# Issuing two expert tiles ahead of the last conditioning tile, and three without waiting for a gather

## The chip, the cores and the metric

The kernel runs on one core of one Trainium2 chip. The metric is the device time of one execution in microseconds (us). TensorE (PE), VectorE (DVE), ScalarE (ACT) and GpSimd (POOL) compute; SyncE (SP) issues nearly all loads. The transfers themselves run on the core's 16 DMA engines, whichever queue they come from.

## The reference

One step of a two-layer decoder trunk, in float32, for 256 prompt tokens and 8 sample tokens (264 in all), with a width of 1024. In short:

```
x += gate1 * GLA(adaLN(x));            x += gate2 * SwiGLU(adaLN(x))          # layer 0
new K, V from adaLN(x)
x += gate1 * stick_breaking(adaLN(x)); x += gate2 * experts(adaLN(x))         # layer 1
y = adaLN(x)

def experts(h):                        # top 2 of 8
    logits = h @ w_router + b_router
    gates  = softmax over the two largest logits, 0 elsewhere
    return sum_e gates[:, e] * ((silu(h @ gate_e) * (h @ up_e)) @ down_e)     # 1024 -> 3584 -> 1024
```

The shift, scale and gate of each adaLN come from `silu(c) @ ada_w + ada_b`; `c` is a vector per sequence.

## The kernel before, in words

Everything up to the router is computed from one stream of weight tiles (`STREAM`): 16 KB in each of 128 partitions, in a ring of three buffers (`ring`). SP issues the loads in the order of the stream. Ahead of each it waits until the tile that had the buffer before has been read out: a projection's tile when it has been split in a high and a low part, a conditioning tile (`ada`) when TensorE has multiplied it (`read_out`). The stream ends with the two tiles of `sb_out`, the attention's output projection, and `ada` 28 to 31, which hold the weights of the final adaLN.

The experts have a stream of their own, 24 tiles for each: 8 of the gate (1792 KB), 4 and 4 of the up projection (2048 and 1536 KB), 4 and 4 of the down projection (2048 and 1536 KB). They use a ring of six buffers (`E_RING`). Buffers 0 and 1 lie over `w_hi` and `w_lo`, which hold the split weights of the projections, so they are free when TensorE has used the last of these (`unit_used` at `NU`). Buffer 2 is a buffer of its own, and its tile already goes out ahead of `ada` 30. Buffers 3, 4 and 5 are the three buffers of the first ring; they come free when `ada` 29, 30 and 31 have been read. From tile 6 on, tile n is issued when TensorE has used tile n - 6 (`tile_used`, L609). The first position always holds expert 0; the others are put in an order by their numbers of tokens, three rounds of 32 tokens for some and two for the light ones (`ROUNDS_AT`), of which the second expert is one.

Which rows an expert takes is found at run time. After the attention, TensorE sums squares (L820), multiplies `ada` 28 and 29 (L773), computes the router's logits (L1204) and turns `h` to token order (L1198). ACT copies the turned `h` and stores it to DRAM on its own queue (`h_rows`, L1826). VectorE picks the top two, counts, and makes the row numbers of the first expert. GpSimd then gathers these rows from DRAM (`expert_rows(0)`, L713), when both the stores and the row numbers are there. TensorE meanwhile multiplies `ada` 30, then `ada` 31, finds the other experts' rows (L1231), turns three rows of conditioning (L1251) and turns `x` (`turn_x`, L1306); then it waits for the gather, turns the gathered rows (L1258) and starts on tile 0 of the first expert (L1269).

SP's last waits ahead of the expert tiles stand in this order: `kv_stored` (the new K and V are in DRAM; GpSimd issues these stores, L708), `unit_used`, tiles 0 and 1, then `expert_rows`, which is the landing of the first gather, and tiles 3 to 5 each behind the `read_out` of its buffer.

Of the kernel before, what the change touches and what calls it, by code (L numbers as in the profile page):

```python
# [38 lines left out]
RING = 3  # L39
# [11 lines left out]
E_RING = 6  # L51
# [55 lines left out]
LAST_IN = [max(n for n, s in enumerate(SLOT_AT) if s == slot) for slot in OLD_SLOTS]  # L107
# [4 lines left out]
DOWN_CHUNKS = (4, 4, 4, 4, 3, 3, 3, 3)  # L112
PER_E = UP_TILES + len(DOWN_CHUNKS)
EARLY_TILE = ("ada", 30)
ROWS_TURN_AT = 21
SPREAD_AT = (1, 3, 5)
PLACED_IN = {p: range(last, p) for last, p in zip([0] + LIGHT, LIGHT)}
# [7 lines left out]
NU = 4 * len(SPLIT)  # L125
# [19 lines left out]
def split_source(i):  # L145
    blocks = ADA_PARTS[PART_OF[i]]
    return len(blocks) > 1 and blocks[2] != blocks[0] + 2


def build(nc, A, O, cap=CAP):  # L150
# [3 lines left out]
    with ctx:  # L154
# [227 lines left out]
        S = {}  # L382
# [54 lines left out]
        e_loaded = new_loaded + [loaded[slot] for slot in OLD_SLOTS]  # L437
        E_LAND0 = [16 * 2, 16 * TT, 1] + [count[slot] for slot in OLD_SLOTS]

        def read_out(kind, i):  # L440

            if kind == "k_cache":
                return S["z_s_ready"], 2 * i + 2
            if kind == "v_cache":
                return S["opv_done"], STRIPS * (i + 1)
            if kind == "ada":
                return S["ada_done"], STRIPS * (i + 1)
            return S["lo_ready"], UNIT_AT[kind, i] + 4
# [14 lines left out]
        def chunks_of(kind, i):  # L463
            return min(KC, FFC - KC * (i % DOWN_ROWS)) if kind == "ffn_down" else 4
# [23 lines left out]
        def up_half(j):  # L488
            return (j - GATE_TILES) // HALF_TILES
# [10 lines left out]
        def ada_source(block):  # L500
            return ((A["ada_w"][block // 12], (block % 12) * 512) if block < 24 else
                    (A["kv_ada_w"], (block - 24) * 512) if block < 28 else (A["final_ada_w"], (block - 28) * 512))
# [11 lines left out]
        def cols8(tile, n=512):  # L514
            return tile[:, 0:KC * n].rearrange("p (k c) -> p k c", k=KC)

        def rows(w, lo, n, c0=0, c1=D):

            return w[lo:lo + n * P, c0:c1].rearrange("(k p) c -> p k c", p=P)


        @block.sync
        def _(eng):
            eng.dma_start(crow[0:1, :], A["c_prompt"]).then_inc(S["c_loaded"], 16)
            eng.dma_start(crow[1:NC9, :], A["c_sample"]).then_inc(S["c_loaded"], 16)
            up, down = A["moe_w_gate_up"][0], A["moe_w_down"][0]

            def load(j, expert):

                i = j % PER_E  # L530
                if i < GATE_TILES:
                    n, width = 1, FE // 4
                    src = up[expert, i * P:(i + 1) * P, 0:FE]
                elif i < UP_TILES:
                    lo, width = HALVES[up_half(i)]
                    n, k = 2, i % HALF_TILES * 2
                    c = FE + lo
                    src = up[expert, k * P:(k + n) * P, c:c + 4 * width]
                else:
                    n = DOWN_CHUNKS[i - UP_TILES]  # L540
                    lo = sum(DOWN_CHUNKS[:i - UP_TILES]) * P
                    width = OUT
                    src = down[expert, lo:lo + n * P, :]
                return (e_ring[j % E_RING][:, 0:n * 4 * width].rearrange("p (k c) -> p k c", k=n),
                        src.rearrange("(k p) c -> p k c" if i < UP_TILES else "(p k) c -> p k c", p=P))

            pages = {}
            for n, (kind, i) in enumerate(STREAM):
                if (kind, i) == EARLY_TILE:
                    eng.wait_ge(S["z_done"], SH // 2)  # L550
                    to, src = load(2, 0)
                    eng.dma_start(to, src).then_inc(e_loaded[2], 16)
                dst, landing = ring[SLOT_AT[n]], loaded[SLOT_AT[n]]
                if kind == "ada" and 4 <= i < 4 + NB * PAGES:
                    b, page = (i - 4) // PAGES, (i - 4) % PAGES
                    pages[b, page] = eng.value_load(A["page_table"][b:b + 1, page:page + 1], min_val=0,
                                                    max_val=A["cache_k"].shape[0] - 1)
                if BEFORE[n] is not None:
                    eng.wait_ge(*read_out(*STREAM[BEFORE[n]]))
                if kind in ("k_cache", "v_cache"):  # L560
                    cache = A["cache_k" if kind == "k_cache" else "cache_v"].rearrange("n s h d -> n s (h d)")
                    for j in range(4):
                        b, page = 2 * i + j // 2, j % 2
                        eng.dma_start(dst[:, j * D:(j + 1) * D], cache[pages[b, page]]).then_inc(landing, 16)
                    continue
                c = i * 512
                if kind == "ada":
                    blocks, r = ADA_PARTS[PART_OF[i]], i - FIRST_OF[i]
                    if len(blocks) == 1:
                        w, c = ada_source(blocks[0])  # L570
                        eng.dma_start(cols8(dst), rows(w, 0, KC, c, c + 512)).then_inc(landing, 16)
                        continue
                    n = 2 if split_source(i) else 4
                    d4 = dst[:].rearrange("p (k c) -> p k c", k=2)
                    for b in range(0, 4, n):
                        w, c = ada_source(blocks[b])
                        eng.dma_start(d4[:, :, b * 512:(b + n) * 512], rows(w, 2 * r * P, 2, c, c + n * 512)).then_inc(landing, 16)
                elif kind == "ffn_up":
                    w = A["ffn_w_gate_up"][0].rearrange("(k p) (s c) -> p k s c", p=P, s=2)[:, :, :, i * 256:(i + 1) * 256]
                    d4 = dst[:].rearrange("p (k s c) -> p k s c", k=KC, s=2)  # L580
                    for s in range(2):
                        eng.dma_start(d4[:, :, s, :], w[:, :, s, :]).then_inc(landing, 16)
                elif kind == "ffn_down":
                    half, r = i // DOWN_ROWS, i % DOWN_ROWS
                    k = chunks_of(kind, i)
                    eng.dma_start(cols8(dst)[:, 0:k, :], rows(A["ffn_w_down"][0], r * D, k, half * 512,
                                                              half * 512 + 512)).then_inc(landing, 16)
                else:
                    w = {"gla_in": A["gla_w_in"][0], "gla_out": A["gla_w_out"][0], "kv": A["kv_w"],
                         "sb_q": A["sb_w_q"][0], "sb_out": A["sb_w_out"][0]}[kind]  # L590
                    eng.dma_start(cols8(dst), rows(w, 0, KC, c, c + 512)).then_inc(landing, 16)

            eng.wait_ge(S["kv_stored"], 16 * 6)
            eng.wait_ge(S["unit_used"], NU)
            for j in (0, 1, *range(3, E_RING)):
                if j == 3:
                    eng.wait_ge(S["expert_rows"], 16)
                if j >= E_RING - RING:
                    eng.wait_ge(*read_out(*STREAM[LAST_IN[j - (E_RING - RING)]]))
                to, src = load(j, 0)  # L600
                eng.dma_start(to, src).then_inc(e_loaded[j], 16)
            expert = 0
            for n in range(E_RING, NE * PER_E):
                if n == PER_E:
                    eng.wait_ge(S["order_ready"], 1)
                if n % PER_E == 0:
                    expert = eng.value_load(expert_no[0:1, n // PER_E:n // PER_E + 1], min_val=1, max_val=NE - 1)
                to, src = load(n, expert)
                eng.wait_ge(S["tile_used"], n - E_RING + 1)  # L609
                eng.dma_start(to, src).then_inc(e_loaded[n % E_RING], 16)  # L610
# [128 lines left out]
        def _(eng):  # L739
# [507 lines left out]
            with eng.If(busiest <= cap):  # L1247
# [125 lines left out]
                for e in range(NE):  # L1373
                    eng.wait_ge(S["xe_act_kept"], e + 1)
                    eng.wait_ge(S["xe_dve_kept"], e + 1)
                    for j in range(PER_E):
# [40 lines left out]
                        last.then_inc(S["tile_used"], 1)  # L1417
                        if j == ROWS_TURN_AT and e in LIGHT[:-1]:
                            eng.wait_ge(S["x_final"], 2 * LIGHT.index(e) + 2)
                        if j == ROWS_TURN_AT and e + 1 < NE:  # L1420
                            eng.wait_ge(S["expert_rows"], 16 * (e + 2))
# [1252 lines left out]
```

## Time and profile before

| | us |
|---|---|
| three runs | 1521.78, 1518.85, 1526.4 |
| median | 1521.78 |
| profiled execution | 1523.23 |
| span of its trace, first to last instruction | 1521.5 |
| PE busy | 1421.3 (93%) |
| PEld (weight loads) busy | 867.7 (57%) |
| DVE busy | 454.8 (30%) |
| ACT busy | 334.1 (22%) |
| POOL busy | 42.8 (3%) |
| DMA | 528.12 MB, mean 347 GB/s |

The times in rows are from the span's start. Busy shares are means over the whole span, in which stages with different limits follow each other; what a change in one stage does is read from that stage. "x3" is three instructions or packets. In a chain of waits a row that begins with DMA is time in which the last engine of the chain waited for that transfer. "To landing" is from the issue of a transfer to its last byte's being announced, so it holds the time that the transfer stands behind others.

### The profile page before, as it was taken

The numbers are of one execution on the slowest core, as the hardware profiler recorded it, in microseconds if no ns is written. First come the engines' busy times: TensorE is split into PE (matmuls) and PEld (weight loads), VectorE is DVE, ScalarE is ACT, GpSimd is POOL, SyncE is SP. The second block draws the span as 40 slices with busy tenths as digits, with TensorE's granted clock in tenths as the row PEclk, the third lists the DMA queues.
The fourth block names the chain that finished last, engine by engine and source line by source line (L and its number), as shares of the span: only waits on it lengthen the run. The fifth ranks groups of instructions, "written<-read, shape, count | busy, mean of one in ns | idle before, by whom it ended". The sixth has DMA issues, their size and how long they took to land.

```text
span 1521.5 us, 32855 instructions
## 1 busy us (share of the span) xinstructions
PE 1421.3 (93%) x15085; PEld 867.7 (57%) x15085; DVE 454.8 (30%) x743; ACT 334.1 (22%) x529; POOL 42.8 (3%) x87
## 2 busy tenths in 40 slices
PE   6999899999999898899998899999987999999975
PEld 3995588989989657544633335435424335345333
DVE  3663664344576824402002002001111010020132
ACT  3653354333355443400010000000000000000001
POOL 3001100000000100000000000000000000000000
PEclk9999899999999999999999999999999999999997
DMA  9657868985567799599999999999999999999992
GB/s 345 237 193 273 329 218 282 320 303 193 182 248 276 282 400 355 218 410 423 401 421 424 408 419 425 412 418 403 407 423 410 422 423 409 421 413 408 420 424 85
DMA packets 108225, 528.12 MB, mean 347 GB/s; under 512 B 5939, under 2 KB 28569, under 8 KB 78386
## 3 DMA queue, kind: packets, MB, share of 16 engines
q1 hardware_dynamic: 101650, 504.42, 83.7%
q0 software_dynamic: 5520, 18.30, 3.5%
q10 hardware_dynamic: 912, 3.24, 0.6%
q8 instruction: 121, 1.98, 0.5%
q14 instruction: 22, 0.18, 0.0%
HBM read 516.86 MB, written 9.08 MB: 346 GB/s over the span
## 4 chain that ended last, share of the span: by engine, by line
PE 58%; DMA 18%; issue 16%; DVE 5%; ACT 1%; POOL 1%; SPq 0%; DVEq 0%; POOLq 0%; ACTq 0%
PE psum L1269 27%; PE psum L1281 12%; DMA ring<-in_moe_w_gate_up 5%; DMA e_ring<-in_moe_w_gate_up 4%; DMA ring<-in_moe_w_down 4%; PE psum L855 3%; PE psum L856 3%; PE psum L857 3%; PE psum L773 2%; DMA e_ring<-in_moe_w_down 2%; PE psum L1291 1%; PE psum L971 1%; DMA ring<-in_ada_w 1%; PE psum L820 1%; DVE w_lo L1972 1%
## 5 line engine op out<-in xcount | busy, mean ns | idle before, releaser
L1269 PE MATMUL psum<-e_ring,xe 128*32 128x512 f32 (+1 forms) x3024 | 286.0, 533 | 13.9 <-DMA e_ring<-in_moe_w_gate_up 13.1
L855 PE MATMUL psum<-hh,w_hi 128*128 128x264 f32 x864 | 250.7, 290 | 8.5 <-DVE hl L2101 2.6
L856 PE MATMUL psum<-hl,w_hi 128*128 128x264 f32 x864 | 246.7, 286 | 0.0
L857 PE MATMUL psum<-hh,w_lo 128*128 128x264 f32 x864 | 246.5, 285 | 0.0
L1269 PE MATMUL psum<-ring,xe 128*32 128x512 f32 (+1 forms) x2352 | 236.2, 555 | 9.4 <-DMA ring<-in_moe_w_gate_up 9.4
L1269 PEld LDWEIGHTS psum<-e_ring,xe 128*32 128x32 f32 x3024 | 101.6, 111 | 190.8 <-issue 178.0
L1972 DVE TENSOR_TENSOR w_lo<-ring,w_hi 128x1024 fp32r<-128x1024 f32 (+1 forms) x132 | 158.0, 1207 | 141.5 <-ACT w_hi L1537 141.4
L855 PEld LDWEIGHTS psum<-hh,w_hi 128*128 128x128 f32 x864 | 164.8, 191 | 20.2 <-issue 13.2
L1269 PEld LDWEIGHTS psum<-ring,xe 128*32 128x32 f32 x2352 | 78.0, 110 | 162.4 <-issue 143.7
L2551 DVE TENSOR_TENSOR act_e<-act_e,psum 128x1536 f32<-128x1536 f32 (+3 forms) x16 | 22.1, 1379 | 481.4 <-PE psum L1269 481.4
L856 PEld LDWEIGHTS psum<-hl,w_hi 128*128 128x128 f32 x864 | 165.0, 191 | 0.0
L857 PEld LDWEIGHTS psum<-hh,w_lo 128*128 128x128 f32 x864 | 164.0, 190 | 0.0
L1537 ACT CAST w_hi<-ring 128x1024 fp32r<-128x1024 f32 (+1 forms) x132 | 135.8, 1034 | 105.8 <-PE psum L857 67.2
L1281 PE MATMUL psum<-ring,at 128*32 128x256 f32 x1530 | 112.9, 379 | 0.0
L1282 PE MATMUL psum<-ring,at 128*32 128x256 f32 x510 | 112.6, 379 | 0.0
L1281 PEld LDWEIGHTS psum<-ring,at 128*32 128x32 f32 x1530 | 65.3, 110 | 42.0 <-issue 1.9
L1845 ACT COPY xe<-psum 128x384 f32<-128x384 f32 (+1 forms) x8 | 3.5, 438 | 351.2 <-PE psum L1258 351.1
L1281 PE MATMUL psum<-e_ring,at 128*32 128x256 f32 x990 | 72.2, 379 | 0.0
L1282 PE MATMUL psum<-e_ring,at 128*32 128x256 f32 x330 | 72.0, 379 | 0.0
L1870 ACT ACTIVATE act_e<-psum 128x1536 f32<-128x1536 f32 (+3 forms) x16 | 18.4, 1152 | 241.5 <-PE psum L1269 241.5
L773 PE MATMUL psum<-ring,c_pad 128*32 128x512 f32 x512 | 65.0, 621 | 0.4 <-DMA ring<-in_ada_w 0.4
L1291 PE MATMUL psum<-ring,at 128*32 128x256 f32 x816 | 47.1, 381 | 17.1 <-DMA ring<-in_moe_w_down 17.1
(416 smaller groups left out, 1372.1 us busy)
## 6 DMA issues: line engine op xcount, KB each, us to landing
e_ring<-in_moe_w_gate_up SPq DMA_DIRECT2D x40, 1792.0 KB, 15.8
ring<-in_moe_w_gate_up SPq DMA_DIRECT2D x24, 2048.0 KB, 19.6
ring<-in_moe_w_gate_up SPq DMA_DIRECT2D x24, 1792.0 KB, 16.0
ring<-in_ada_w SPq DMA_DIRECT2D x20, 2048.0 KB, 10.4
e_ring<-in_moe_w_gate_up SPq DMA_DIRECT2D x24, 1536.0 KB, 17.9
ring<-in_moe_w_down SPq DMA_DIRECT2D x24, 1536.0 KB, 17.8
ring<-in_moe_w_down SPq DMA_DIRECT2D x16, 2048.0 KB, 16.6
e_ring<-in_moe_w_down SPq DMA_DIRECT2D x16, 2048.0 KB
```

The lines of the kernel that those rows point to most:

```text
L773: last = eng.matmul(part_bank(i)[g * STRIP:(g + 1) * STRIP, :], c_pad[:, k, :], cols8(slot("ada", i))[:, at, :], start=half == 0 and i == ...
L855: eng.matmul(to, wh, ah, start=start, stop=False)
L856: eng.matmul(to, wh, al, start=False, stop=False)
L857: return eng.matmul(to, wl, ah, start=False, stop=stop)
L1269: last = eng.matmul(outs[r][s * STRIP:(s + 1) * STRIP, :].rearrange("p (c i) -> p c i", c=4), tokens[:, r * STRIP:(r + 1) * STRIP], pieces ...
L1281: eng.matmul(outs[r][strip, :], tokens[:, strip], w, start=start, stop=stop, skip_group_check=True)
L1282: last = eng.matmul(outs[r][CAP:P, :], tokens[:, r * STRIP:(r + 1) * STRIP], rest, start=start, stop=stop, skip_group_check=True)
L1291: last = eng.matmul(outs[r][s * STRIP:(s + 1) * STRIP, :], tokens[:, s % 2 * STRIP:(s % 2 + 1) * STRIP], w, start=first and r == 0, stop=s ...
L1537: eng.copy(unit(w_hi, kind, m, ks), quarter(slot(kind, i), kind, m % 4, ks)).then_inc(S["hi_ready"], 1)
L1870: eng.activation(act_of(half, n), psum[:, half * n * 512:(half + 1) * n * 512].rearrange("p (r c) -> p r c", r=n)[:, :, 0:width], ACT.Silu ...
L1972: eng.tensor_tensor(unit(w_lo, kind, m, ks), quarter(slot(kind, i), kind, m % 4, ks), unit(w_hi, kind, m, ks), ALU.subtract).then_inc(S["l ...
L2551: eng.tensor_tensor(act_of(half, rounds), act_of(half, rounds), psum[:, half * rounds * 512:(half + 1) * rounds * 512].rearrange("p (r c) ...
```

## The change

SP issues tiles 0 and 1 of the first expert ahead of `ada` 31 instead of behind it, with the two waits that guarded them. Tiles 3, 4 and 5 follow `ada` 31 and no longer wait for the gather; the waits on their buffers stay.

```
+FIRST_TILES = ("ada", 31)
...
                 if (kind, i) == EARLY_TILE:
                     eng.wait_ge(S["z_done"], SH // 2)
                     to, src = load(2, 0)
                     eng.dma_start(to, src).then_inc(e_loaded[2], 16)
+                if (kind, i) == FIRST_TILES:
+                    eng.wait_ge(S["kv_stored"], 16 * 6)
+                    eng.wait_ge(S["unit_used"], NU)
+                    for j in (0, 1):
+                        to, src = load(j, 0)
+                        eng.dma_start(to, src).then_inc(e_loaded[j], 16)
                 dst, landing = ring[SLOT_AT[n]], loaded[SLOT_AT[n]]
...
-            eng.wait_ge(S["kv_stored"], 16 * 6)
-            eng.wait_ge(S["unit_used"], NU)
-            for j in (0, 1, *range(3, E_RING)):
-                if j == 3:
-                    eng.wait_ge(S["expert_rows"], 16)
-                if j >= E_RING - RING:
-                    eng.wait_ge(*read_out(*STREAM[LAST_IN[j - (E_RING - RING)]]))
+            for j in range(3, E_RING):
+                eng.wait_ge(*read_out(*STREAM[LAST_IN[j - (E_RING - RING)]]))
                 to, src = load(j, 0)
                 eng.dma_start(to, src).then_inc(e_loaded[j], 16)
```

## Rows read from the trace of the kernel before

**Rows 1.** The page: busy share of the DMA engines in 40 slices of the span.

```profile
DMA  9657868985567799599999999999999999999992
```

**Rows 2.** Chain of waits, 780 to 1500 us: start, us, what.

```profile
783.92 18.22 DMA e_ring<-in_moe_w_gate_up
...
1472.19 20.58 DMA ring<-in_moe_w_down
```

**Rows 3.** Busy time by engine in windows: length, engines, PEclk, DMA share, GB/s.

```profile
650.00:1490.00 840.00, 796.55 (x10197) 355.02 (x10190) 96.11 (x121) 38.44 (x54) 5.41 (x6) 0.99 1.01 415
...
612.00:618.00 6.00, 6.00 (x41) 3.51 (x43) 2.61 (x5) 0.90 (x2) 0.00 (x0) 1.00 0.00 0
639.00:644.00 5.00, 3.58 (x19) 3.25 (x18) 1.02 (x5) 1.65 (x4) 1.00 (x1) 0.51 0.28 84
```

**Rows 4.** Timeline of SP's DMA issues, 575 to 700 us: start, us, instruction, count.

```profile
602.79 15.15 SPq L577 DMA_DIRECT2D ring<-in_final_ada_w  x2
618.05 0.88 SPq L601 DMA_DIRECT2D e_ring<-in_moe_w_gate_up  x2
643.58 1.31 SPq L601 DMA_DIRECT2D ring<-in_moe_w_gate_up  x3
651.69 9.40 SPq L610 DMA_DIRECT2D e_ring<-in_moe_w_gate_up  x3
```

**Rows 5.** Waits of SP, 540 to 800 us: total us, times, longest.

```profile
SPq L601 <- DMA xe_rows<-h_rows,row_from: 24.3, 1, 24.3
```

**Rows 6.** Timeline of PE, 612 to 640 us.

```profile
611.73 0.28 PE L857 MATMUL psum<-hh,w_lo 128*128 128x264 f32 x1
...
615.51 3.64 PE L773 MATMUL psum<-ring,c_pad 128*32 128x512 f32 x32
...
630.02 1.92 PE L773 MATMUL psum<-ring,c_pad 128*32 128x512 f32 x16
...
632.31 1.92 PE L773 MATMUL psum<-ring,c_pad 128*32 128x512 f32 x16
```

**Rows 7.** Timeline of POOL, 440 to 660 us; idle time before, and its releaser.

```profile
517.71 3.12 POOL L708 DMA_DIRECT2D out<-work  x6
639.36 1.00 POOL L713 DMA_INDIRECT xe_rows<-h_rows,row_from  x1 [118.53 <-DMA h_rows<-h_tok]
```

**Rows 8.** DMA issues, 617 to 618 us: count, KB each, median us to landing.

```profile
ring<-in_final_ada_w SPq DMA_DIRECT2D x1, 2048.0 KB, 7.7
```

**Rows 9.** DMA issues, 660 to 662 us.

```profile
e_ring<-in_moe_w_gate_up SPq DMA_DIRECT2D x1, 2048.0 KB, 14.8
```

**Rows 10.** DMA issues, 729 to 731 us.

```profile
ring<-in_moe_w_down SPq DMA_DIRECT2D x1, 1536.0 KB, 10.7
```

**Rows 11.** Timeline of ACT, 584 to 660 us.

```profile
626.64 0.36 ACTq L1826 DMA_DIRECT2D h_rows<-h_tok  x1
```

**Rows 12.** DMA queues, 630 to 634 us: packets, MB, share (q1 SP's, q10 ACT's).

```profile
q1 hardware_dynamic: 81, 1.15, 83.2%
q10 hardware_dynamic: 78, 0.32, 19.4%
```

**Rows 13.** DMA queues, 634 to 639 us; before them GB/s in 40 slices.

```profile
GB/s 262 213 311 197 295 328 459 361 361 393 459 459 442 360 426 361 393 311 33 66 0 115 0 0 0 0 33 33 33 33 0 33 33 33 33 0 33 0 0 0
...
q10 hardware_dynamic: 226, 0.76, 37.4%
```

**Rows 14.** Instructions on the tile xe_rows, whole span: gathers, issue to landing.

```profile
DMA to landing us min/median/max: 4.2/10.4/11.8
```

**Rows 15.** Timeline of PE, 640 to 660 us.

```profile
641.19 3.62 PE L1306 MATMUL psum<-ident,x 128*128 128x128 f32 x16
...
646.92 13.41 PE L1269 MATMUL psum<-e_ring,xe 128*32 128x512 f32 x140 [0.85 <-DVE xe L2493]
```

**Rows 16.** Busy time by engine in windows, as rows 3.

```profile
856.00:861.00 5.00, 5.00 (x28) 1.23 (x27) 0.00 (x0) 0.00 (x0) 0.00 (x0) 0.50 1.02 430
861.00:866.00 5.00, 5.00 (x60) 1.84 (x56) 0.00 (x0) 0.00 (x0) 0.00 (x0) 1.00 1.03 433
```

## The prediction

> **What bounds the kernel now.** I read the page's DMA line first, then the chain by time, then narrow windows around the place where the change acts. The DMA line shows nines over the last 60% of the span, with a dent only in its sixteenth slice [rows 1]. In the chain the waits that come back from the second expert on are waits for expert tiles, 18 to 24 us each, the last at 1472 [rows 2]. From 650 to 1490 us the 16 DMA engines are busy 1.01 of the time at a mean of 415 GB/s [rows 3]. So from 650 us to the end the kernel is a train of expert tiles on the DMA engines, and TensorE lives off it. A gain in this stage is an earlier train; a loss is a later one. By that rate a 1792 KB tile takes 1.835 MB / 415 GB/s = 4.4 us, a 2048 KB tile 5.05 us and a 1536 KB tile 3.8 us.
>
> Ahead of the train the engines do have free time: nothing moves from 612 to 618 (0 GB/s), and 84 GB/s from 639 to 644 [rows 3]. The SP queue explains both. It issues ada 30 at 602.8, ada 31 at about 617.6 (the second of the two in that row, which ends at 617.9), tiles 0 and 1 at 618.05, and then nothing until 643.58, when tiles 3 to 5 go out; tile 6 follows at 651.69, when TensorE has used tile 0 [rows 4]. The silence is one wait of 24.3 us for the gather [rows 5]. The first 6 us of free time are ada 31 waiting for TensorE to have read ada 28.
>
> **The change, part by part.**
>
> *Tiles 0 and 1 earlier.* They now go out ahead of ada 31, when the last sb_out unit is used (611.73 + 0.28 = 612.0 [rows 6]) instead of at 618.05. The other wait that moves with them, for the k and v stores, is long met: these are issued from 517.7 [rows 7], 85 us earlier. SP stands at this wait from 603 on, and behind it are only ada 31 and the other tiles. Ada 31 can't go before ada 28 has been read, halfway through the 3.64 us that start at 615.51, about 617.4 [rows 6]; so its issue stays. Its bytes now stand behind those of two tiles.
>
> *Is ada 31 late?* On an empty queue it takes 7.7 us to land [rows 8], 5.05 of them transfer, 2.65 start and end. Counting 2 us of start, tiles 0 and 1 move from 614.0 to 622.8 and ada 31 until 627.9. TensorE wants it at 632.31 [rows 6]: 4.4 us of cover, and nothing is lost. If that cover were gone, each us beyond it would hold up TensorE's last preparations for the first expert.
>
> *Tiles 3 to 5 without the gather.* Each goes when the ada tile in its slot is read: tile 3 at 615.51 + 3.64 = 619.2, tile 4 at 630.02 + 1.92 = 631.9, tile 5 at 632.31 + 1.92 = 634.2 [rows 6], in place of 643.6. Three DMA issues move; none is added. Tile 3's data end near 632.4. Tiles 4 and 5 start about 634 and end near 643. So all six buffers are full before TensorE starts, and the engines then stand idle until tile 6 can be issued, about 652: the ring has no seventh place.
>
> *What the earlier train is worth.* Not the 25 us by which the tiles move. I measure how far the DMA runs behind its issues. At 661 a 2048 KB tile takes 14.8 us to land [rows 9] against 7.7 on an empty queue [rows 8]: 7.1 us of work ahead of it. At 729.7 a 1536 KB tile takes 10.7 us [rows 10]; alone it would take 3.8 + 2.65 = 6.4, so 4.3 us are left. Over the first expert TensorE sets the pace of the issues, and this lead falls from 7.1 to 4.3. In the changed kernel it starts near zero instead of at 7.1. It can't become negative: where it would, the engines idle. So at the end of the first expert the train is ahead of its old place by the smallest lead it had before, 4.3 us (bounds: 0, if engines with hardly a queue lose their turn-around at each tile; 7.1, if the fall does not repeat). From the second expert on TensorE waits for tiles [rows 2], and everything behind is moved with the train. I take **-4.3 us**.
>
> *What it costs: the first gather.* Before, the h rows are stored from 626.6 on [rows 11] while tiles 0 and 1 move. From 630 to 634 the stores get 78 packets beside 81 of the weights, one for one, and 0.32 MB in 4 us, 0.08 MB/us [rows 12]. Then the SP queue is empty, and the other 0.76 MB go by 639, nearly all of them before 636.5, with one slow end [rows 13]. At 639.36 GpSimd issues the gather [rows 7]; it lands in 4.2 us, the fastest of eight (the others run beside the full train, median 10.4) [rows 14]. TensorE asks for it when it is through turning x, at 641.19 + 3.62 = 644.8, so the gather has 1.2 us to spare [rows 15]. In the changed kernel the SP queue is empty only between tile 3 and tile 4, some 1.1 us. Stores until 632.9: 0.23 MB; in the gap perhaps 0.38; the remaining 0.47 MB at 0.08 take 5.9 us, to 640; with the old slow end of 2 to 3 us, 642 to 643. Lower bound: no later than now, cost 0. Upper bound: no gap at all, 1.08 / 0.08 = 13.5 us from 630, 643.5, with the slow end 645.8; gather issued 646.2, landed 650.4, 5.6 us after 644.8. I take the middle, which my estimate of the stores (644.8 + 2 to 3) also gives: **+2.8 us** of later start for TensorE, and so of tile 6 and the train. By the fixed cost in the Trainium skill, "DMA: Bandwidth & Descriptors", section "Anatomy of one DMA — SWDGE (gpsimd) path" (about 2.0 us plus bytes at 436 GB/s), this gather of 96 rows of 4 KB would take an estimated 2.9 us; the trace has 4.2. With it, and all else as here, the start would be 1.3 us earlier and the total 1.3 us lower; the measured 4.2 stands in my sum.
>
> *The clock.* TensorE's granted clock over 639 to 644 is 0.51 (near 1.2 GHz) [rows 3], before the first expert starts. After the 4 us wait near 852 it is at 0.50 over 856 to 861, with 28 matmuls where the next 5 us have 60 [rows 16]: half of 5 us lost, 2.5. In the changed kernel the new wait stands right behind a stretch at the low clock, so the first tile probably starts low. Bounds: 0 and 2.5; I take **+1.5 us**, nearer the row, as only part of the stretch is still low. The Trainium skill, "TensorE: Matmul & The Clock Gate", section "Part 1: The HAM clock gate (the "warmup" mystery)", has the throttled state as the default that activity releases, which charges a late gather a second time; by that rule alone the whole 2.5 would be due, 1 us more than I take.
>
> Sum: -4.3 + 2.8 + 1.5 = 0.0. The profiled execution took 1523.2 us (span 1521.5, 1.7 around it), 1.4 above the median of the three runs, 1521.8. Forecast against the median: **1521.8 us**.
>
> **Rivals.** A change of 0.5% is 7.6 us; below it a measurement of this kernel can't be told from no change.
> - *The gather is not late.* If the stores get through in the gap, TensorE starts at its old time and the clock does as before: -4.3, 1517.5 us. For it: the stores move 0.76 MB as soon as the SP queue is empty [rows 13]. Against: the gap is short.
> - *The whole lead is kept as well.* Then -7.1, 1514.7 us. Against: the first expert's issues are at TensorE's pace, and the lead fell.
> - *Slower: the gather is later than the train gains.* The stores run all the way beside tiles 3 to 5, +5.6, and the clock costs 2.5: +3.8, 1525.6 us. It decides from a start more than 4.3 us late, clock included. If the gather also met weights and took 10.4 instead of 4.2 [rows 14], 6.2 more: 1531.8. Against that: with all six buffers full the SP queue is empty when the gather goes.
> - *It does nothing.* If tiles 3 to 5 went out no earlier, because their slots came free late, the total would stay at 1521.8; but the slots are free by 634.2 [rows 6].
>
> **Chances.** Forecast (late by 1 to 4 us, ends within some 3 us of no change) 0.55; gather not late 0.24; whole lead 0.05; slower at 1525.6 0.12, at 1531.8 0.03; nothing 0.01. Faster by over 0.5% needs the whole lead and a little more: 0.04. Slower by over 0.5% is the 1531.8 case with the upper tail of the one before: 0.04. Within 0.5%: 0.92. The range reaches below the case without a late gather (1517.5) and above the slow one (1525.6), by the 2 us or so that the bounds leave: 1515.5 to 1527.
>
> **What would show it.** Tiles 0 and 1 issued near 612, ada 31 still near 617.6, tiles 3, 4 and 5 near 619, 632 and 634, no SP wait for the gather. Weights moving from 614 to about 643, and a new hole in the DMA from there to TensorE's first used tile. The gather issued at 641 to 645 instead of 639.36, TensorE's first expert matmul near 650 instead of 646.92, at a low clock. A 2048 KB tile near 661 landing in some 8 us, not 14.8. The first long wait in the second expert, at 783.9 + 18.2 before, ends within some 3 us of its old time. I am wrong if the first matmul starts at 647 (then it is faster), after 652 (slower), or if landing times near 661 stay at 14 us.

## The result: slightly slower, and the profile after

| | before | after |
|---|---|---|
| median, us | 1523.7 (22 runs, 1515.39 to 1528.78) | 1528.13 (22 runs, 1524.47 to 1532.56) |
| profiled execution: time, span, us | 1523.2, 1521.5 | 1526.11, 1524.4 |
| ratio, after to before | | 1.0033, 95% interval [1.0023, 1.0044] |

The change costs about 0.0033 x 1523.7 = 5.0 us. With more runs the median of before is 1523.7, not the 1521.8 of the first three; the forecast of no change would read 1523.7 on that base. The time lies outside the range given, by 1.1 us; on the later base the range would have ended at 1528.9, so that it lies outside is in part the base's doing. But the change was forecast as nothing, and it is a loss clear of noise. The changed kernel is slower by less than the 0.5% that was taken as the least that a measurement tells from no change; 22 runs of each resolve less than that.

Single executions drift by some us before they reach the place of the change, so all comparisons of profiles below count from one mark: the start of TensorE's x32 matmuls on ada 28 and 29, 615.51 before [rows 6] and 613.97 after. Lines of the code behind the changed loop stand two higher than before. First, SP's timeline after; columns are start, us, instruction and count:

```profile
610.56 0.82 SPq L559 DMA_DIRECT2D e_ring<-in_moe_w_gate_up  x2
616.03 0.38 SPq L584 DMA_DIRECT2D ring<-in_final_ada_w  x1
617.74 15.42 SPq L603 DMA_DIRECT2D ring<-in_moe_w_gate_up  x3
654.82 9.40 SPq L612 DMA_DIRECT2D e_ring<-in_moe_w_gate_up  x3
```

It answers [rows 4]; of SP's waits in 540 to 800 us the 24.3 for the gather [rows 5] is gone, and one for the last sb_out unit is new:

```profile
SPq L556 <- PE psum L859: 8.9, 1, 8.9
```

Tiles 0 and 1 go out ahead of ada 31, which keeps its place (2.06 us after the mark, about 2.1 before). Tiles 3 to 5 go out from 3.8 to 18.9 us after the mark instead of from 28.1 (the row of the three ends at 19.2, with the last instruction's 0.3). But tile 6 goes at 654.82, 40.85 after the mark, where it had gone at 36.18: **4.67 us later**. TensorE's and GpSimd's timelines show why:

```profile
639.66 3.62 PE L1308 MATMUL psum<-ident,x 128*128 128x128 f32 x16
...
646.31 1.54 PE L1260 MATMUL psum<-ident,xe_rows 96*128 96x96 f32 x8 [3.04 <-DMA xe_rows<-h_rows,row_from]
...
648.71 11.85 PE L1271 MATMUL psum<-e_ring,xe 128*32 128x512 f32 x108 [0.85 <-DVE xe L2495]
```

```profile
640.40 1.00 POOL L715 DMA_INDIRECT xe_rows<-h_rows,row_from  x1 [120.99 <-DMA h_rows<-h_tok]
```

The gather is issued 26.43 us after the mark (before 23.85 [rows 7]). TensorE, through with turning x, stands 3.04 us for it; before, the gather had landed 1.2 us ahead of that point [rows 14, 15]. The first expert's matmul starts 34.74 after the mark, before 31.41: 3.33 us later. From there to tile 6's issue it takes 654.82 - 648.71 = 6.11 us, before 651.69 - 646.92 = 4.77: 1.34 more, and the windows show the clock as its cause (columns as in [rows 3]; the first row is of before, in the same place of the expert):

```profile
646.90:649.00 2.10, 2.08 (x20) 0.80 (x24) 0.80 (x6) 0.00 (x0) 0.88 (x1) 1.00 1.00 430
```

```profile
642.00:646.00 4.00, 1.28 (x6) 0.88 (x5) 0.00 (x0) 1.37 (x3) 0.00 (x0) 0.50 0.45 122
649.00:651.00 2.00, 2.00 (x12) 0.45 (x8) 0.52 (x3) 0.00 (x0) 0.57 (x1) 0.50 0.31 84
652.00:654.00 2.00, 2.00 (x28) 0.73 (x24) 0.00 (x0) 0.00 (x0) 0.00 (x0) 1.00 0.00 0
```

At 649 to 651 the granted clock is 0.50 (1.2 GHz) with 12 matmuls in 2 us; at 652 to 654 it is 1.00 with 28, and before had 1.00 from the expert's first matmul on. TensorE is busy all the time, so half speed from 648.71 to 651 and 0.77 to 652 costs an estimated 1.4 us. The last two columns show the hole that six full buffers leave: no weights move until tile 6. The 84 GB/s are the second expert's gather, and of the 122 GB/s at 642 to 646, 0.49 MB, the first gather itself is 0.39 MB.

Now the DMA side. The queues in 628.5 to 632.5, then 632.5 to 640 (packets, MB, share; q1 is SP's, q10 the stores'):

```profile
q1 hardware_dynamic: 64, 0.70, 54.0%
...
q10 hardware_dynamic: 187, 0.70, 43.0%
```

```profile
q1 hardware_dynamic: 216, 2.85, 91.6%
...
q10 hardware_dynamic: 117, 0.38, 12.4%
```

Beside the end of tile 3 and in the gap behind it the stores get 0.70 MB through; the last 0.38 MB meet tiles 4 and 5, and the last packets take until after 639. The gather that follows moves beside the rest of tile 5: from its issue at 640.40 to its use at 646.31 the weights' queue moves 0.70 MB. So the predicted cost is there. The gain is not. These rows of the chain are to be compared with [rows 2]:

```profile
787.04 18.09 DMA e_ring<-in_moe_w_gate_up
...
961.51 0.81 PE psum L1260 x8
...
1476.35 18.92 DMA ring<-in_moe_w_down
...
1514.32 1.88 PE psum L1442 x8
```

A row that begins with DMA runs from the issue of a transfer to its landing, not over TensorE's wait alone, as the text ahead of the rows and the prediction have it: in before TensorE stands still for tiles from 0.2 to 4.1 us at a time, 43 us in all from 650 to 1490, and for none between 645 and 797. Counted from the mark, the first transfer of the chain lands 191.16 us after it, before 186.63: 4.53 later; the last one lands 4.04 later. From tile 6's issue to the issue of that first one it is 132.22 us, before 132.23: up to there TensorE alone sets the pace of the issues in both kernels.

The same two PE rows before (they are matmuls that turn the rows of the third expert, and the kernel's last turn):

```profile
959.21 0.81 PE psum L1258 x8
...
1511.45 1.88 PE psum L1440 x8
```

At the third expert the changed kernel is 347.54 - 343.70 = 3.84 us late, at the last turn 900.35 - 895.94 = 4.41. Of the 4.67 us that tile 6 is late, the earlier train has given back 0.14 at the first landing of the chain and 0.8 at the third expert. The landings of two tiles, number 8 and number 23 (the last of the first expert), issued at 663 to 665 and at 732 to 734:

```profile
e_ring<-in_moe_w_gate_up SPq DMA_DIRECT2D x1, 2048.0 KB, 9.7
```

```profile
ring<-in_moe_w_down SPq DMA_DIRECT2D x1, 1536.0 KB, 9.8
```

The first fell from 14.8 [rows 9], 2 us above the 7.7 of an empty queue [rows 8]. The second was to fall from 10.7 [rows 10] to 6.4, and fell to 9.8.

### The profile page after: what moved, and what is told of

It reads as the page before. It is cut to its first block, busy times and chain, and to the rows that moved or that the text cites. A ratio compares the mean times of both kernels' runs of the same rounds, so it can differ in the third digit from the quotient of the medians.

```text
span 1524.4 us, 32854 instructions
## 1 busy us (share of the span) xinstructions
PE 1425.9 (94%) x15085; PEld 863.2 (57%) x15085; DVE 454.8 (30%) x743; ACT 334.1 (22%) x529; POOL 43.4 (3%) x87
## 4 chain that ended last, share of the span: by engine, by line
PE 61%; issue 17%; DMA 15%; DVE 4%; ACT 1%; POOL 1%; SPq 0%; POOLq 0%; DVEq 0%; ACTq 0%
PE psum L1271 28%; PE psum L1283 12%; DMA ring<-in_moe_w_down 4%; DMA e_ring<-in_moe_w_gate_up 4%; DMA ring<-in_moe_w_gate_up 3%; PE psum L857 3%; PE psum L858 3%; PE psum L859 3%; PE psum L775 2%; PE psum L1293 2%; DMA e_ring<-in_moe_w_down 1%; PE psum L822 1%; PE psum L973 1%; PE psum L1108 1%; DVE w_lo L1974 1%
## 5 line engine op out<-in xcount | busy, mean ns | idle before, releaser
L1283 PE MATMUL psum<-ring,at 128*32 128x256 f32 x1530 | 112.9, 379 | 0.0
L1284 PE MATMUL psum<-ring,at 128*32 128x256 f32 x510 | 112.6, 379 | 0.0
L1293 PE MATMUL psum<-ring,at 128*32 128x256 f32 x816 | 51.6, 409 | 14.9 <-DMA ring<-in_moe_w_down 14.9
```

Source lines behind the costliest of these rows:

```text
L1283: eng.matmul(outs[r][strip, :], tokens[:, strip], w, start=start, stop=stop, skip_group_check=True)
L1284: last = eng.matmul(outs[r][CAP:P, :], tokens[:, r * STRIP:(r + 1) * STRIP], rest, start=start, stop=stop, skip_group_check=True)
L1293: last = eng.matmul(outs[r][s * STRIP:(s + 1) * STRIP, :], tokens[:, s % 2 * STRIP:(s % 2 + 1) * STRIP], w, start=first and r == 0, stop=s ...
```

## The experiments

Two theories stood against each other after the result. **Start:** the train's earlier place is worth next to nothing, and what is lost is TensorE's late start. **Its rivals** put the loss into the clock, or hold that the early train would pay once the gather came in time. Each ratio is against runs of before on the same chip; the marks are against the one profiled execution of before. One table for all; it counts from the mark in one profiled execution of each and gives the difference to before. "Tiles 3 to 5" is the issue of tile 3; "turned" are the two PE rows just shown.

| kernel | tiles 3 to 5 | gather issued | first expert's matmul | tile 6 issued | third expert turned | last turn | ratio [95%] |
|---|---|---|---|---|---|---|---|
| after | -24.3 | +2.58 | +3.33 | +4.67 | +3.84 | +4.41 | 1.0033 [1.0023, 1.0044] |
| tile3_early | tile 3 only | -1.76 | 0.0 | 0.0 | +0.2 | -3.6 | 0.9995 [0.9979, 1.0011] |
| tiles01_early | -6.0 | -5.9 | 0.0 | 0.0 | -0.4 | -0.8 | 0.9996 [0.9977, 1.0015] |
| no_gather_wait | -24.3 | +4.01 | +7.59 | +10.19 | +7.95 | +6.9 | 1.0081 [1.0061, 1.0101] |
| later_train | +2.36 | -0.2 | 0.0 | 0.0 | +2.36 | +2.9 | 1.0012 [0.9994, 1.0029] |
| small_packets | early | -3.16 | 0.0 | 0.0 | -1.8 | +0.6 | 1.0007 [0.9989, 1.0025] |
| rows_first | -6.0 | -5.9 | -2.35 | -2.35 | -3.3 | -1.8 | 0.9999 [0.9981, 1.0016] |
| rows_first_x_later | -6.0 | -5.9 | -4.94 | -2.87 | -3.5 | -2.5 | 0.9993 [0.9974, 1.0012] |
| warm_wait | early | +3.06 | +2.73 | +4.40 | +3.31 | +5.1 | 1.0045 [1.0028, 1.0061] |

Between the third expert and the end single executions wander by 2 to 4 us either way (the last two columns of marks), so marks are read up to the third expert, and the ratio says what it comes to.

**tile3_early.** Tiles 0, 1 and 3 go early, 4 and 5 wait for the gather: the train is one tile (4.4 us) ahead, and the stores keep a gap of their own.

```
 for j in range(3, E_RING):
+    if j == 4:
+        eng.wait_ge(S["expert_rows"], 16)
```

> Tiles 0, 1 and 3 go out early; tiles 4 and 5 wait for the gather again. Theory start (the total moves by TensorE's later start, and an earlier train gives 1 us at most): the stores meet only tile 3, the gather is on time, TensorE's first expert starts at its old place (647, give or take the shift of the whole run), total 0 to -1 us against before. Theory train (as predicted, the train's lead counts in full down to zero): the train is one tile, 4.4 us, ahead at tile 6, and the total falls by about 4 us.

The start is the old one to 0.02 us, the third expert comes 0.16 later, and the ratio is 1. A train of one more tile with no delay to TensorE brings nothing. From tile 6 to the first wait for a tile both kernels issue their tiles at the same distances, so what a landing is shorter by is the lead of the train. Tiles 15, 16 and 17 in before (issued at 693 to 694, 698 to 699, 703 to 705):

```profile
ring<-in_moe_w_gate_up SPq DMA_DIRECT2D x1, 1536.0 KB, 12.5
...
ring<-in_moe_w_down SPq DMA_DIRECT2D x1, 2048.0 KB, 12.2
...
ring<-in_moe_w_down SPq DMA_DIRECT2D x1, 2048.0 KB, 12.0
```

The same three and tile 23 in this kernel (issued at 692 to 694, 697 to 699, 702 to 704, 728 to 730):

```profile
ring<-in_moe_w_gate_up SPq DMA_DIRECT2D x1, 1536.0 KB, 8.1
...
ring<-in_moe_w_down SPq DMA_DIRECT2D x1, 2048.0 KB, 8.3
...
ring<-in_moe_w_down SPq DMA_DIRECT2D x1, 2048.0 KB, 11.3
...
ring<-in_moe_w_down SPq DMA_DIRECT2D x1, 1536.0 KB, 10.3
```

The train is 4.4 us ahead at tile 15, 3.9 at tile 16, 0.7 at tile 17 and 0.4 at tile 23. At tile 16 no queue is left: a tile of 2048 KB by itself takes 8.5 us too (tiles_alone, below). In the changed kernel the three landings are 7.9, 9.7 and 11.1, the same course. Windows of before (first) and of this kernel show what the engines do, in stretches that begin about 40 and 78 us after the issue of tile 6 in either kernel:

```profile
692.00:712.00 20.00, 20.00 (x217) 8.31 (x213) 4.95 (x4) 0.00 (x0) 0.00 (x0) 1.00 1.02 424
...
730.00:746.00 16.00, 16.00 (x304) 11.62 (x299) 0.00 (x0) 0.00 (x0) 0.00 (x0) 1.00 1.02 427
```

```profile
691.00:711.00 20.00, 20.00 (x216) 8.35 (x212) 4.94 (x4) 0.00 (x0) 0.00 (x0) 1.00 0.97 378
...
729.00:745.00 16.00, 16.00 (x303) 11.65 (x296) 0.00 (x0) 0.00 (x0) 0.00 (x0) 1.00 0.97 380
```

TensorE's matmuls match to one; the DMA moves 378 and 380 GB/s instead of 424 and 427. That is 20 x 46 = 0.92 MB and 16 x 47 = 0.75 MB less, 2.2 and 1.8 us of full rate: 4.0 of the 4.4 us.

The single packets of the two traces say how. In before an engine is without a packet for 0.01 us in either stretch; here it is for 0.95 and 0.65 us, as a mean of the 16. And there are slow packets where the queue has run out: 52 of 770 and 33 of 452 weight packets moved at under 20 GB/s, where 26 is the median, against 2 of 1017 and 3 of 516 in before. They cost another 1.2 us for each engine in either stretch. Idle time and slow packets together make up the 4.0 us.

Nor do the engines finish together. The trace has 16 announcements for each tile, and the landing is the last of them. For tile 17 they come 9.5 to 12.0 us after the issue in before and 6.9 to 11.3 here; alone such a tile takes 6.8 to 8.5. Read as one for each engine, the first engines have nothing left ahead of them while the last is 2.8 us behind what it takes alone. What holds the last one back isn't shown.

**tiles01_early.** Only tiles 0 and 1 go early; 3 to 5 wait for the gather.

```
 for j in range(3, E_RING):
+    if j == 3:
+        eng.wait_ge(S["expert_rows"], 16)
```

> Only the first part of the change: tiles 0 and 1 ahead of ada 31, tiles 3 to 5 wait for the gather. Theory start: stores and gather meet less than before, start on time, total 0 to -1 us. Theory train: the gather may land 1 to 2 us earlier and with it tiles 3 to 5, so -1 to -2 us. If the order with ada 31 itself costs something, it shows here as a total above before and a late ada 31.

With tiles 0 and 1 out of the way the stores are through early, and the gather goes out 5.9 us sooner. So this half of the change lets tiles 3 to 5 go 6.0 us earlier at no cost. It is worth 0.40 us at the third expert and nothing that the ratio shows.

```profile
629.82 0.99 POOL L717 DMA_INDIRECT xe_rows<-h_rows,row_from  x1 [112.63 <-DVE row_from L2458]
```

The gather is now released by VectorE's list of rows: the stores no longer set it.

**no_gather_wait.** The other half alone: tiles 0 and 1 stay, the wait goes.

```
 for j in (0, 1, *range(3, E_RING)):
-    if j == 3:
-        eng.wait_ge(S["expert_rows"], 16)
```

> Only the second part of the change: tiles 0 and 1 behind ada 31 as before, tiles 3 to 5 do not wait for the gather. Theory start: the SP queue has no gap, so the stores share it all the way and the gather meets tile 5; TensorE's first expert starts 5 us or more later than before, at the low clock; total +5 to +8 us, more than the whole change. Theory train: the train is 4 us earlier at the cost of a start 3 us later, total about 0.

This half carries the loss, and more of it than the whole change: 12.3 us by its ratio (0.0081 x 1522), above the 5 to 8 expected. There is no gap for the stores, and the gather moves beside weights:

```profile
639.34 1.00 POOL L711 DMA_INDIRECT xe_rows<-h_rows,row_from  x1 [122.52 <-DMA h_rows<-h_tok]
```

```profile
648.08 1.54 PE L1256 MATMUL psum<-ident,xe_rows 96*128 96x96 f32 x8 [7.31 <-DMA xe_rows<-h_rows,row_from]
```

TensorE stands 7.31 us. From issue to use the gather takes 8.74 us, where the gather of before took 4.2 [rows 14]. This is the mechanism of the worst case in the prediction. The profiled execution ends only 6.9 late, and the profiled time, 1526.67, is the lowest of the kernel's eight; the 12.3 us go by the ratio, and which part of them lies behind the third expert in the other runs isn't seen.

**later_train.** From before: tiles 3 to 5 wait a little longer, for the turned rows, so that the train comes later and TensorE doesn't.

```
     if j == 3:
-        eng.wait_ge(S["expert_rows"], 16)
+        eng.wait_ge(S["xe_turned"], 2)
```

> The kernel before, but tiles 3 to 5 wait until the gathered rows have been turned, some 2.5 us later; stores, gather and TensorE's start are untouched. Both theories: the train is 2.5 us later from tile 3 on, and the total rises by about 2.5 us, as the second expert waits for its tiles. A third theory (the first tiles' place doesn't matter at all, since TensorE paces the first expert): 0.

Tiles 3 to 5 go 2.36 us later, and the third expert comes 2.36 us later. The landing of tile 23, at 731 to 733, is 14.4. So the value of the train's place has a corner: later costs a us for each us, earlier gives next to nothing, and before stands near that corner. By the runs' ratio alone the cost isn't resolved from zero.

**tiles_alone.** To measure a tile on empty engines: from tile 8 on, within the first expert, SP waits for each tile to land before it issues the next.

```
+    if 8 <= n < PER_E:
+        eng.wait_ge(e_loaded[(n - 1) % E_RING], E_LAND0[(n - 1) % E_RING] + 16 * ((n - 1) // E_RING + 1))
```

> A probe on the kernel before: each tile 8 to 23 of the first expert is issued only when the tile ahead of it has landed, so each lands from an empty queue. The prediction took 2.65 us over the transfer for every kind: 7.7 us for 2048 KB and 6.4 us for 1536 KB. Theory start: the down tiles need more than that alone (the queue was hardly ahead at the smallest landing time of before, 10.7 us for 1536 KB), so 9 to 10 us or more. Theory train: 6.4 and 7.7. The first expert becomes slower by design, some 50 us.

The program took 1569.39 us in its one run, as it must with a serial train. Rows of its issues at 735 to 737 and at 768 to 770:

```profile
ring<-in_moe_w_down SPq DMA_DIRECT2D x1, 2048.0 KB, 8.5
```

```profile
ring<-in_moe_w_down SPq DMA_DIRECT2D x1, 1536.0 KB, 6.4
```

The 6.4 us that the prediction worked out for a 1536 KB tile alone is right to about a us (these tiles took 6.2 to 7.6, those of 2048 KB 7.3 to 8.6), and the guess in this expectation that it would be 9 to 10 falls: a slow tile by itself isn't what holds the landing of tile 23 near 10.

**small_packets.** All of the change, but tiles 3 to 5 are each issued as four DMAs of a quarter of the columns, 3.5 KB in a row's packet where it was 14. Each of the four announces its landing, so the count that TensorE waits for (`E_LAND0`) rises by 3 x 16.

```
-eng.dma_start(to, src).then_inc(e_loaded[j], 16)
+for c in range(0, FE, FE // 4):
+    eng.dma_start(to[:, :, c:c + FE // 4], src[:, :, c:c + FE // 4]).then_inc(e_loaded[j], 16)
...
-count[slot]
+count[slot] + 48
```

> The changed kernel, with tiles 3, 4 and 5 each loaded by four transfers of 896 columns, so that a row comes in packets of 3.5 KB in place of 14 KB. If the stores of the h rows and the gather are late because the engines take one packet of each queue in turn, they now get nearly half of the engines beside the tiles: the stores end 3 us or more earlier, TensorE's start is at most 1 us late, and the total falls from before +4.5 to about before +0 to +1. If something else holds the stores back, start and total stay as in the changed kernel.

```profile
638.56 1.00 POOL L716 DMA_INDIRECT xe_rows<-h_rows,row_from  x1 [117.09 <-DMA h_rows<-h_tok]
```

```profile
649.30 13.74 PE L1272 MATMUL psum<-e_ring,xe 128*32 128x512 f32 x144 [0.85 <-DVE xe L2496]
```

The mark of this kernel is at 617.87: the gather goes out at 20.69, 5.7 us sooner than after, TensorE starts at 31.43 as before, and the loss is gone. The queues of this kernel at 634 to 636, as in [rows 12]:

```profile
q10 hardware_dynamic: 124, 0.44, 54.1%
q1 hardware_dynamic: 124, 0.39, 47.8%
```

Packet for packet again, but now the stores move 0.44 MB in 2 us where it was 0.32 in 4. The stores' lateness is thus a matter of how many bytes a weight packet holds while it takes its turn with a packet of the stores. The kernel brings no gain over before, although the train is now early and TensorE is in time: the case "the gather is not late" made real, and by its ratio it is no faster. (Its profiled execution is 1.8 us ahead at the third expert and 0.6 behind at the end.)

**rows_first.** From tiles01_early: TensorE turns the first expert's rows ahead of the three rows of conditioning (they wait for `last_gains`) and of x, and ScalarE keeps them first.

```
+eng.wait_ge(S["expert_rows"], 16)
+turn_rows(6, CAP_AT[0])
 eng.wait_ge(S["last_gains"], 1)
...
-eng.wait_ge(S["expert_rows"], 16)
-turn_rows(6, CAP_AT[0])
```

> Tiles 0 and 1 early, tiles 3 to 5 behind the gather (as in tiles01_early, where the gather lands 6 us before TensorE asks for it), and TensorE turns the gathered rows ahead of the conditioning rows and of x, in a gap in which it waited for VectorE; ScalarE copies them first. TensorE's first expert starts 1.4 us earlier than before. Theory start: total -1.4 us against before, about what the profile can show and the times hardly can. Theory train: as tiles01_early, 0 to -0.5 us.

Here TensorE's start is what moves, by 2.35 us, and it is kept: 3.28 at the third expert (2.35 and 0.93 of train). The ratio, with an interval of 2.6 us to either side, neither shows nor excludes it.

**rows_first_x_later.** As that, and turning x goes into the second expert, so that the first expert starts right behind its rows.

```
+TURN_X_AT = (9, 11)
...
-turn_x()
-eng.wait_ge(S["once_kept"], 5)
+eng.wait_ge(S["once_kept"], 1)
...
+if e == LIGHT[0] and j in TURN_X_AT:
+    turn_x(TURN_X_AT.index(j))
```

> As rows_first, and the turning of x (3.6 us of TensorE) is moved out of the way into the second expert, where TensorE waits for tiles anyway. The first expert starts about 5 us earlier than before, at the low clock at first, which takes 2 us back. Theory start: total -3 to -5 us, since the train is 6 us earlier in this kernel and can follow: an earlier train pays once TensorE starts earlier. Theory train: 0 to -0.5 us.

The first matmul comes 4.94 us earlier, tile 6 only 2.87: taken out from ahead of the expert, the turning of x leaves tile 0 to run at a granted clock of 0.50, and 2.1 us go there. 0.9993 is the lowest ratio of all, and not separable from 1: 1.1 us less by the ratio, short of the 3 to 5 expected, though its interval reaches to 4.0. No kernel here was shown to beat before.

**warm_wait.** All of the change, and in the wait for the gather TensorE multiplies x with a tile of ones, into a bank that the turned rows then overwrite (three matmuls of 256 columns in float32, which compute nothing of the result).

```
 turn_x()
+eng.wait_ge(S["h_tok_kept"], 2 * TT)
+for n in range(WARM):
+    eng.matmul(pb[7][:, 0:TP], ones[:], x[:, n % KC, 0:TP], start=True, stop=True)
```

> The changed kernel with three idle-time matmuls of 256 columns (their result is used by nothing) where TensorE waits for the late gather. If the low clock at the start of the first expert comes from that wait, tile 0 takes about 4.8 us again in place of 6.1, and tile 6 is issued about 1.3 us earlier against the logits than in the changed kernel; the gather stays late by about 3 us, and the total stays above before by 2.5 to 4 us. If the clock falls for what lies ahead of the wait alone, tile 0 still takes 6 us.

The expectation missed. The rows of TensorE from the added matmuls on:

```profile
650.38 2.27 PE L1375 MATMUL psum<-x,ones 128*128 128x256 f32 x6
...
653.68 0.88 PE L1261 MATMUL psum<-ident,xe_rows 96*128 96x96 f32 x8 [1.04 <-DMA xe_rows<-h_rows,row_from]
...
655.42 15.41 PE L1272 MATMUL psum<-e_ring,xe 128*32 128x512 f32 x144 [0.85 <-DVE xe L2499]
```

In windows of one us the granted clock was 0.50 until 652, about 1.00 from 652 to 655, and 0.50 again from 656 to 658, under the expert's own matmuls. So it rose as the added matmuls ended, at 652.65, and fell after a stretch in which TensorE only turned the gathered rows. From 655.42 to tile 6's issue at 661.86 it took 6.44 us, no less than the 6.11 of after. The kernel is slower by 0.0045, like the one without the extra matmuls. So the clock's share of the loss was not taken away by an experiment; its 1.3 us rest on the timeline and the windows of the changed kernel.

## Why the prediction missed, step by step

- **Tiles 0 and 1, and ada 31: right.** Issued 3.4 us ahead of the mark, forecast 3.5. TensorE takes up ada 31 16.80 us after the mark in both kernels: nothing lost.
- **Tiles 3 to 5: right.** Issued 3.8 to 18.9 after the mark, forecast 3.7 to 18.7. All buffers are full before TensorE starts, and the hole is there. Tile 5 lands later than thought, 31.6 after the mark where the data were to end near 27.5.
- **What it costs, the first gather: right in mechanism, 0.5 us short.** +2.8 forecast, +3.33 measured. The gather went out 2.58 late and landed in 5.9, not 4.2. The SP queue was not empty when it went, as the prediction held: 0.70 MB of tile 5 moved beside it. The fixed-cost rule of the Trainium skill, "DMA: Bandwidth & Descriptors", section "Anatomy of one DMA — SWDGE (gpsimd) path", gave an estimated 2.9 us for it; the traces don't agree, with 4.2 in before and 5.9 here. The section "Queues, rings and completion order" of the same page of the Trainium skill has each engine take turns between its queues at packet boundaries; the trace agrees, with 78 packets beside 81 [rows 12], and small_packets shows what follows from it for bytes.
- **The clock: right.** +1.5 forecast, 1.34 measured; the upper bound of 2.5 was not charged.
- **What the earlier train is worth: this step failed.** It took the landing of one tile in before, 10.7 us, less the 6.4 us that the tile takes alone, as 4.3 us of lead that could be spent down to zero. 0.14 us were measured at the first landing of the chain and 0.8 at the third expert. The train did start ahead: at tile 15 it lands in 7.9 us against 12.5. But the queue runs out behind it, and at tile 17 it is 11.1 against 12.0. "It can't become negative: where it would, the engines idle" makes a dry queue cost its idle time alone, with 16 engines as one. In tile3_early the slow packets cost more than the idle time (1.2 us beside 0.95, and 1.2 beside 0.65), and the last engine stays behind the first ones, which have nothing to do. The lower bound named there, "0, if engines with hardly a queue lose their turn-around at each tile", was the right end. The tile of the prediction, number 23, landed in 9.6 to 10.7 us in all eight kernels with an early train; it stands behind the place where the lead is lost. And "From the second expert on TensorE waits for tiles" is early: the first wait ends at 798 in before, so the lead could be lost up to there, while the prediction read it at two tiles, 661 and 730. Between them it is no straight fall from 7.1 to 4.3: tile 17 at 12.0 stands 3.5 above the 8.5 of tiles_alone.

The two costs add up to tile 6's 4.67; less the 0.8 of the train this is the third expert's 3.84 by the way the 0.8 was read, so it is no test of it. The last turn has 4.41 and the ratio 5.0 [3.5 to 6.7 by its interval]. In the other early kernels the third expert has got back from -0.1 to 2.2 us of tile 6's delay, so the 0.8 is within what single executions wander; at the first landing of the chain, seven of the eight lie between 0.14 us ahead of before and 1.2 behind it, counted from tile 6 (in rows_first_x_later the chain shows another tile there). Of the rivals "slower: the gather is later than the train gains" came nearest: tile 6 was 4.67 late, above the 4.3 from which it was said to decide. Its reasons were off, since the stores had their gap; with 0.14 to 0.8 for the train it decides from a start less than 1 us late. "The gather is not late" would not have been 4.3 us faster either, as small_packets and tiles01_early show. The chance of 0.92 for a change within 0.5% covers what was found; the side it lies on was given too little.

## What to carry to other kernels

A queue's lead over its engines isn't worth its full length. Before it is counted as a gain, follow the landings tile by tile up to the first wait: where a tile would land in about the time it takes alone, the lead is lost, and with it more than the idle time. When a wait is taken away to let bulk transfers go, ask which small transfer now shares the engines with them: it gets a packet for a packet, and few bytes. A later start of the engine that paces the issues is passed on in full here, an earlier issue of its transfers hardly at all.

## What the runs showed of the hardware

- Engines whose queue runs out lose more than the time in which they have nothing to do. In tile3_early at 691 to 711 they moved 378 GB/s, with 0.95 us idle for each engine and 52 of 770 weight packets under 20 GB/s; in before, with an estimated 3.5 us or more of queue (tile 17's 12.0 less the 8.5 of tiles_alone), 424 GB/s, 0.01 us and 2 of 1017. The slow packets count as busy, so the busy share falls from 1.02 to 0.97 only. Why they are slow isn't shown.
- Share follows packet size. The same 1.08 MB of stores let the gather go 20.69 us after the mark beside weights in 3.5 KB packets, and 26.43 us after it beside weights in 14 KB packets.
- In warm_wait the granted clock rose to about 1.00 at 652, as the added matmuls (650.38 to 652.65) ended, and was 0.50 again at 656 to 658, under the first expert's own, after a stretch in which TensorE only turned the gathered rows. What would have held it isn't shown.
